# Moving DMA issues to ScalarE's queue, and the ends of one stage, in a hybrid-attention step

## The chip, the cores and the metric

The kernel runs on one core of a Trainium2 chip. The metric is device time in microseconds (us) of one launch. A core has engines that run their own instruction streams and meet through semaphores: TensorE (PE, with PEld for its weight loads), VectorE (DVE), ScalarE (ACT), GpSimd (POOL) and SyncE (SP), which here does nothing but issue transfers. SPq and ACTq are the queues of transfers issued by SP and by ACT; all of them move data by the core's 16 DMA engines.

## The reference, cut to what matters

```python
h = _rms(x) * (1 + scale) + shift
z = h @ w_in        # q_a, k_a, v_a, gate_a, q_b, k_b, v_b, f_b, gate_b, m_a, m_b
logf = log_sigmoid(f_b + b_f)
# branch a: 4 heads, two maps each, 64 wide: softmax of q.k/8 - slope*dist, causal; p0 - lam*p1, times v
# branch b: 8 heads of 64: softmax of q.k/8 + F_q - F_k, causal, F = cumsum(logf); times v
y = (sigmoid(m_a) * (o_a*silu(gate_a)) @ w_out_a + sigmoid(m_b) * (o_b*silu(gate_b)) @ w_out_b) @ w_o
out = x + gate_res * y
```

2048 prompt rows and 32 sample rows (whose old keys lie in paged caches), width 1024, one layer, float32. The sample rows also need `cache_b_logf`, gathered page by page.

## The kernel before

The program is a row of blocks; at the end of a block all engines meet, so the next one starts when the last of them is through. The change touches three that follow each other.

`forget` makes log-sigmoids and their running sums, and stores five results in DRAM (`logf_prompt`, `logf_sample`, `bias_col`, two halves of `bias_row`). SP issues these stores, behind loads that it issues ahead for the next block, and ends the block by waiting for them.

`gates_and_maxima`, the joint stage, does two things at once. The first is the last six chunks of 512 columns of `z` (gates, mixes): 54 *tiles*, (chunk c, row group j) with nine j to a chunk, of 24 matmuls each into one of two PSUM banks `z`; ACT copies a finished tile to `out` (`copy`, a ring of three) and SP stores it. A chunk's weights are eight pieces of 128 x 512 (`load_gate_w`), each 256 KB into one of two raw places, then split by DVE into a high and a low part (`split`). Within tile (c, j) DVE splits piece j-1 of chunk c+1, as its first work in that tile, and piece j is asked for. The second is a pre-pass over the 16 score maps for the softmax shifts: 384 *tasks* of up to 1024 columns. PE writes a task's scores into one of three slots (`score`), DVE takes the negated maximum (`top`), and for the first 192 tasks (branch a) ACT also takes the exponentials and their sum (`total`). PE may write task x once ACT's total of task x-3 is done. A plan puts the tasks between the gate matmuls: `due` says before which matmul, `upto[n]` how many tasks are emitted by the end of tile n; all are done TAIL tiles before the last. Then DVE and ACT turn the maxima and sums into shifts (`neg_max`), which go to DRAM and come back as rows of `qm`. SP also loads the first keys and queries of the next block here.

`attention_a` is branch a. Its first scores need `k2`, `km` (low key halves and two rows of ones), `q2`, `qm`; its first product with values needs the whole of `v_hi` and `v_lo`.

SP's order in a gate tile decides what follows below:

```python
for n, (c, j) in enumerate(tiles):      # before
    if n: store(n - 1)                  # waits for ACT's copy of tile n-1
    ...                                 # loads of later maps, 4 to 8 transfers when due
    if c + 1 < len(gw.chunks) and j < KD: load_gate_w(k, sp, c + 1, j)
```

Of the kernel before, what the change touches and what calls it, by code (L numbers as in the profile page):

```python
# [824 lines left out]
def forget(k):  # L825
# [4 lines left out]
    with ExitStack() as ctx:  # L830
# [19 lines left out]
        with nc.Block() as block:  # L850
# [10 lines left out]
            @block.sync  # L861
            def _(sp):
                sp.dma_start(bf[:], t["b_f"].to_broadcast([P, HB])).then_inc(loaded, 16)
                for kt in range(5):
                    load_gate_w(k, sp, 0, kt)
                for x in range(2):
                    load_max_q(k, sp, x)
                    load_max_k(k, sp, x)
                sp.wait_ge(logf_done, 1)
                sp.dma_start(t["logf_prompt"].rearrange("(t p) h -> p t h", p=P), k.logf[:, 0:TILES, :]).then_inc(stored, 16)  # L870
                sp.dma_start(t["logf_sample"], k.logf[0:SR, TILES, :]).then_inc(stored, 16)
                sp.wait_ge(bias_done, 2)
                sp.dma_start(k.bias_col.rearrange("u p t -> p u t"), bias_c[:]).then_inc(stored, 16)
                sp.wait_ge(lo_done, 1)
                for part, rows in ((HI, rows_hi), (LO, rows_lo)):
                    sp.dma_start(k.bias_row[part].rearrange("(g r) p -> r g p", g=2), rows[:].bitcast(F32)).then_inc(stored, 16)
                sp.wait_ge(stored, 80)

            @block.scalar
            def _(act):  # L880
                step = Tally(act_step)
                act.wait_ge(x_done, 1)

                step.inc(nc.scalar.activation(ab[:], x[:], ACT.Abs))
                step.wait(act)
                step.inc(nc.scalar.activation(ab[:], ab[:], ACT.Exp, scale=-1.0))
                step.wait(act)
                step.inc(nc.scalar.activation(ab[:], ab[:], ACT.Ln, bias=1.0))
                act.wait_ge(turned, 1)
                nc.scalar.activation(rows_hi[:], ps_t[:, :, 0:P], ACT.Copy).then_inc(hi_done, 1)  # L890

            @block.vector
# [50 lines left out]
def att_buffers(k, ctx):  # L943


    _, _, sem = tools(k, ctx, "map")
    sb = lambda name, shape, dt: ctx.enter_context(k.nc.sbuf_tensor(f"map_{name}", shape, dt, side="right"))
    a = Store()
    a.q2 = sb("q2", [P, 2, SEQ], F32R)
    a.qm = sb("qm", [P, 2, SEQ], F32R)  # L950
    a.k2 = [sb("k2_0", [P, 2, SEQ], F32R)]
    q2, qm, k2 = (x[:].rearrange("p m s -> p (m s)") for x in (a.q2, a.qm, a.k2[0]))
    a.max_q2, a.max_k2, a.max_qm = q2, k2, qm
    a.max_km = [x[:, 3 * 1024:4 * 1024] for x in (q2, qm, k2)]
    a.max_q, a.max_k = ([sem(f"max_{n}{s}") for s in range(3)] for n in "qk")
    a.q_in = [sem(f"q_in{g}") for g in range(TILES // GROUP)]
    a.k_in, a.v_in = [sem("k_in0"), sem("k_in1")], [sem("v_in0"), sem("v_in1")]
    k.att = a

# [18 lines left out]

def load_km(k, sp, h):

    a, b = k.att, h % 2
    unit = lambda ap: a_pair(ap.rearrange("a (b d) s -> (a b) d s", b=2))[h]
    sp.dma_start(a.km[b][0:DH].bitcast(F32), unit(k.k_lo)).then_inc(a.k_in[b], 16)
    sp.dma_start(a.bias[b][:], k.bias_col[h]).then_inc(a.k_in[b], 16)

# [73 lines left out]
def gates_and_maxima(k):  # L1059
# [32 lines left out]
    with ExitStack() as ctx:  # L1092
# [8 lines left out]
        stored = [sem(f"stored{i}") for i in range(R)]  # L1101
        pages_in, lf_in = sem("pages_in"), sem("lf_in")
        w_split, w_step, z_done, z_read = gw.split, sem("w_step"), sem("z_done"), sem("z_read")
# [4 lines left out]
        with nc.Block() as block:  # L1108
            @block.sync
            def _(sp):  # L1110
                ahead = 4
                for kt in range(5, KD):
                    load_gate_w(k, sp, 0, kt)

# [7 lines left out]
                for n, (c, j) in enumerate(tiles):  # L1122
                    if n:
                        store(n - 1)
                    while ahead < len(loads):
# [7 lines left out]
                        ahead += 1  # L1133
                    if c + 1 < len(gw.chunks) and j < KD:
                        load_gate_w(k, sp, c + 1, j)
                    if n == NZ - TAIL:
# [3 lines left out]
                        for g in range(TILES // GROUP):  # L1140
                            load_q(k, sp, 0, g, without_shift=True)
                    if n == NZ - 1:
                        sp.wait_ge(lo_done, 1)
                        for part in range(2):
                            sp.dma_start(k.neg_max[part].rearrange("(g r) p -> r g p", g=2), rows[part][:].bitcast(F32)).then_inc(shift_stored, 16)
                        sp.wait_ge(shift_stored, 32)
                        for g in range(TILES // GROUP):
                            load_q(k, sp, 0, g, shift_only=True)
# [4 lines left out]
            @block.gpsimd  # L1153
            def _(pool):
                cache_f = t["cache_b_logf"].rearrange("z n r h -> (z n) r h")
                pool.dma_start(k.pages[:], t["page_table"].rearrange("b n -> (b n)").unsqueeze(0)).then_inc(pages_in, 16)
                pool.wait_ge(pages_in, 16)
                with pool.Fori(0, NB) as b:
                    for g in range(NPG):
                        pg = pool.value_load(k.pages[0:1, ds(b * NPG + g, 1)], min_val=0, max_val=cache_f.shape[0] - 1)  # L1160
                        pool.dma_start(k.lf[:, g, ds(b, 1), :], cache_f[ds(pg, 1)].rearrange("n r h -> r n h")).then_inc(lf_in, 16)
                pool.wait_ge(lf_in, 16 * NB * NPG)

            @block.scalar
            def _(act):
# [7 lines left out]
                def total(x):  # L1173
# [4 lines left out]
                                         accum_out=sums[:, kh, u, qt:qt + 1]).then_inc(sum_done, 1)  # L1178

                x = 0  # L1180
                for n in range(NZ):
                    if n:
                        copy(n - 1)
                    while x < min(upto[n], NTA):
                        total(x)
                        x += 1
                    if n == NZ - TAIL:
                        act.wait_ge(over_done, 1)
                        nc.scalar.activation(over[:], over[:], ACT.Exp).then_inc(scaled, 1)
                        act.wait_ge(over_done, 2)  # L1190
                        nc.scalar.activation(logs[:], sums[:, 0, :, :], ACT.Ln).then_inc(log_done, 1)
                act.wait_ge(turned, 1)
                nc.scalar.activation(rows[HI][:], s_ps[:, 0, 0:2 * P].rearrange("p (g c) -> p g c", g=2), ACT.Copy).then_inc(hi_done, 1)
                copy(NZ - 1)

            @block.vector
            def _(dve):
# [24 lines left out]
                for n, (c, j) in enumerate(tiles):  # L1222
# [5 lines left out]
                    if n == NZ - TAIL:  # L1228
# [10 lines left out]
                        for kh in range(2):  # L1239
# [5 lines left out]
                        nc.vector.tensor_tensor(shift[:, 0:NA, :], shift[:, 0:NA, :], logs[:], ALU.subtract).then_inc(neg_done, 1)  # L1245
                dve.wait_ge(hi_done, 1)
                nc.vector.tensor_tensor(rows[LO][:], s_ps[:, 0, 0:2 * P].rearrange("p (g c) -> p g c", g=2),
                                        rows[HI][:].bitcast(F32), ALU.subtract).then_inc(lo_done, 1)

            @block.tensor  # L1250
            def _(pe):
# [31 lines left out]
                for n, (c, j) in enumerate(tiles):  # L1283
                    while x < NT_ and due[x] <= n * MM:
                        score(x)
                        x += 1
                    if n == NZ - 1:
                        pe.wait_ge(neg_done, 1)
# [18 lines left out]
def attention_a(k):  # L1307
# [16 lines left out]
    with ExitStack() as ctx:  # L1324
# [4 lines left out]
        a.bias = [sb(f"bias_{b}", [P, TILES]) for b in range(2)]  # L1329
        ones = sb("ones", [P, SEQ // 2])  # L1330
        pf = sb("pf", [P, PR, 2, 512])
# [6 lines left out]
        turned = ps("turned", [P, 2, GROUP, P])  # L1338
        ones_done, s_done, p_done, diff_done, hi_act, hi_dve, split_done, pv_done = (
            sem(n) for n in ("ones_done", "s_done", "p_done", "diff_done", "hi_act", "hi_dve", "split_done", "pv_done"))  # L1340
        acc_read, turned_done, o_done = sem("acc_read"), sem("turned_done"), sem("o_done")
        stored = [sem("stored0"), sem("stored1")]

        with nc.Block() as block:
            @block.sync
            def _(sp):
# [4 lines left out]

                load_km(k, sp, 0)
                load_v(k, sp, 0)
# [21 lines left out]
            @block.gpsimd  # L1375
            def _(pool):
                nc.gpsimd.memset(ones[:], 1.0).then_inc(ones_done, 1)

            @block.scalar
            def _(act):  # L1380
                act.wait_ge(ones_done, 1)
                for b in range(2):
                    for c in range(4):
                        last = nc.scalar.activation(a.km[b][DH:AUG, c // 2, (c % 2) * (SEQ // 2):(c % 2 + 1) * (SEQ // 2)], ones[DH:AUG, :], ACT.Copy)
                    last.then_inc(ones_done, 1)

                def cast(n):
# [77 lines left out]
            def _(pe):  # L1465
                pe.wait_ge(ones_done, 3)

                def scores(n):
# [3 lines left out]
                    if n % NH == 0:  # L1472
                        pe.wait_ge(a.k_in[h % 2], 64 * (h // 2 + 1))
                    if kt == 0:
# [962 lines left out]
```

## Time and profile before

| | us |
|---|---|
| median of three runs (lowest to highest) | 3127.65 (3127.55 to 3131.71) |
| profiled execution, its own time | 3134.33 |
| its span, first to last instruction | 3132.6 |
| `forget` | 1080 to 1106 |
| joint stage | 1106 to 1693 |
| of it, while totals run on ACT | 1106 to 1405 |
| `attention_a` | 1693 to about 2000 |

Times in the trace count from the span's start. TensorE is busy for 2786.9 us, 89% of the span, so what counts is where it idles or runs at a low clock. A row of the timeline gives start, duration, engine, source line, operation, destination <- sources, shape, and in brackets the idle time of that engine before it with the instruction that ended it.

### The profile page before, as it was taken

The numbers are of one execution on the slowest core, as the hardware profiler recorded it, in microseconds if no ns is written. First come the engines' busy times: TensorE is split into PE (matmuls) and PEld (weight loads), VectorE is DVE, ScalarE is ACT, GpSimd is POOL, SyncE is SP. The second block draws the span as 40 slices with busy tenths as digits, with TensorE's granted clock in tenths as the row PEclk, the third lists the DMA queues.
The fourth block names the chain that finished last, engine by engine and source line by source line (L and its number), as shares of the span: only waits on it lengthen the run. The fifth ranks groups of instructions, "written<-read, shape, count | busy, mean of one in ns | idle before, by whom it ended". The sixth has DMA issues, their size and how long they took to land. (4 is left out here: it accounts for less than half of the span.)

```text
span 3132.6 us, 37148 instructions
## 1 busy us (share of the span) xinstructions
PE 2786.9 (89%) x12679; PEld 2049.6 (65%) x12679; DVE 1667.9 (53%) x2904; ACT 1048.2 (33%) x1862; POOL 196.7 (6%) x177
## 2 busy tenths in 40 slices
PE   5699999967999789899996988699997888499999
PEld 1488888855777566667774766477775322388886
DVE  2422135644265366667772877588887222545553
ACT  0411122233122256650003777555554111322221
POOL 1000002210022220000000000000001000000100
PEclk9799999987999889999997999899999899699999
DMA  5332355434453354533327552435352541543431
GB/s 208 117 101 78 100 188 158 128 123 130 143 161 103 107 126 114 123 92 100 86 76 170 133 131 64 102 84 119 74 111 78 163 143 54 204 134 121 134 124 56
DMA packets 277141, 372.84 MB, mean 119 GB/s; under 512 B 78515, under 2 KB 169779, under 8 KB 269205
## 3 DMA queue, kind: packets, MB, share of 16 engines
q1 hardware_dynamic: 275898, 370.67, 42.2%
q8 instruction: 73, 1.20, 0.2%
q0 software_dynamic: 1056, 0.13, 0.1%
q14 instruction: 72, 0.59, 0.1%
q10 hardware_dynamic: 42, 0.25, 0.0%
HBM read 259.90 MB, written 111.07 MB: 118 GB/s over the span
## 5 line engine op out<-in xcount | busy, mean ns | idle before, releaser
L454 PE MATMUL proj_z<-proj_w_hi,h_hi 128*128 128x512 f32 (+1 forms) x1200 | 475.3, 396 | 0.0
L454 PE MATMUL proj_z<-proj_w_hi,h_lo 128*128 128x512 f32 (+1 forms) x1200 | 469.8, 392 | 0.0
L454 PE MATMUL proj_z<-proj_w_lo,h_hi 128*128 128x512 f32 (+1 forms) x1200 | 468.7, 391 | 0.0
L1213 DVE TENSOR_REDUCE max_neg_top<-max_s_ps 128x1 f32<-128x1024 f32 (+7 forms) x384 | 347.2, 912 | 137.1 <-PE max_s_ps L1278 90.3
L454 PEld LDWEIGHTS proj_z<-proj_w_hi,h_lo 128*128 128x128 f32 (+1 forms) x1200 | 221.4, 184 | 53.3
L454 PEld LDWEIGHTS proj_z<-proj_w_lo,h_hi 128*128 128x128 f32 (+1 forms) x1200 | 221.9, 185 | 50.4
L454 PEld LDWEIGHTS proj_z<-proj_w_hi,h_hi 128*128 128x128 f32 (+1 forms) x1200 | 221.6, 185 | 49.7
L1627 ACT ACTIVATE att_b_pf<-att_b_s_ps,att_b_bias 128x512 f32<-128x512 f32 (+1 forms) x320 | 194.1, 626 | 159.1 <-PE att_b_s_ps L1678 81.6
L1655 DVE TENSOR_TENSOR att_b_p_lo<-att_b_pf,att_b_p_hi 128x512 fp32r<-128x512 f32 (+1 forms) x320 | 196.0, 612 | 11.0
L1177 ACT ACTIVATE max_s_ps<-max_s_ps,max_neg_top 128x128 f32<-128x128 f32 (+2 forms) x192 | 161.5, 841 | 107.7 <-DVE max_neg_top L1213 107.0
L1408 ACT ACTIVATE att_a_pf<-att_a_s_ps,att_a_bias 128x512 f32<-128x512 f32 (+3 forms) x320 | 182.2, 631 | 40.2 <-PE att_a_s_ps L1481 22.7
L1302 PE MATMUL max_z<-gate_w_hi,h_lo 128*128 128x512 f32 (+1 forms) x432 | 178.6, 413 | 0.0
L1302 PE MATMUL max_z<-gate_w_hi,h_hi 128*128 128x512 f32 (+1 forms) x432 | 178.1, 412 | 0.0
L1302 PE MATMUL max_z<-gate_w_lo,h_hi 128*128 128x512 f32 (+1 forms) x432 | 177.9, 412 | 0.0
L581 POOL TENSOR_TENSOR proj_rstd<-proj_rstd,keep_neg_half 128x8 f32<-128x8 f32 (+1 forms) x68 | 111.5, 1639 | 833.9 <-DVE proj_rstd L755 833.9
L701 DVE CAST proj_w_hi<-proj_w_raw 128x512 fp32r<-128x512 f32 x144 | 60.7, 421 | 185.5 <-PE proj_z L454 175.3
L1273 PE MATMUL max_s_ps<-map_k,map_q 128*128 128x512 f32 (+2 forms) x320 | 124.6, 389 | 38.8 <-ACT max_s_ps L1177 24.2
L1653 DVE CAST att_b_p_hi<-att_b_pf 128x512 fp32r<-128x512 f32 (+1 forms) x320 | 122.0, 381 | 64.5 <-ACT att_b_pf L1627 63.1
L1425 DVE SCALAR_TENSOR_TENSOR att_a_pc<-att_a_pf,keep_neg_lam 128x512 f32<-128x512 f32 (+3 forms) x160 | 107.1, 670 | 80.6 <-ACT att_a_pf L1408 79.6
L1677 PE MATMUL att_b_s_ps<-att_b_q,att_b_k 128*128 128x512 f32 (+1 forms) x320 | 120.9, 378 | 25.8 <-DMA att_b_bias<-scratch_bias_col 25.8
L683 ACT ACTIVATE proj_z_sb<-proj_z 128x512 f32<-128x512 f32 (+1 forms) x68 | 40.7, 598 | 305.4 <-PE proj_z L454 305.4
L1710 PE MATMUL att_b_acc<-att_b_p_hi,att_b_v 128*128 128x512 f32 (+1 forms) x320 | 129.6, 405 | 9.3 <-DVE att_b_p_lo L1655 9.3
(326 smaller groups left out, 5313.3 us busy)
## 6 DMA issues: line engine op xcount, KB each, us to landing
proj_w_raw<-in_w_in SPq DMA_DIRECT2D x144, 256.0 KB, 3.6
mrg_mix<-scratch_mixes SPq DMA_DIRECT2D x16, 1024.0 KB, 4.8
ada_w<-in_w_ada SPq DMA_DIRECT2D x8, 1536.0 KB, 9.0
map_qm<-scratch_q_hi SPq DMA_DIRECT2D x48, 256.0 KB
gate_w_raw<-in_w_in SPq DMA_DIRECT2D x44, 256.0 KB, 4.1
map_k<-scratch_k_hi SPq DMA_DIRECT2D x37, 256.0 KB
norm_x_in<-in_x_prompt SPq DMA_DIRECT2D x4, 2048.0 KB, 10.1
scratch_mixes<-proj_out SPq DMA_DIRECT2D x32, 256.0 KB, 2.2
```

What stands on the lines that cost most here:

```text
L454: ins = nc.tensor.matmul(out, left(*lt), right(*rt), start=first and n == 0, stop=last and n == len(terms) - 1)
L581: nc.gpsimd.tensor_tensor(rstd[0:pn, :], rstd[0:pn, :], k.neg_half[0:pn, :], ALU.pow).then_inc(rstd_done, 1)
L1177: nc.scalar.activation(s, s, ACT.Exp, bias=neg_top[:, kh, u, qt:qt + 1], accum_out=sums[:, kh, u, qt:qt + 1]).then_inc(sum_done, 1)
L1213: nc.vector.tensor_reduce(neg_top[:, kh, u, qt:qt + 1], s_ps[:, x % SLOTS, 0:width[x]], AX.X, ALU.max, negate=True).then_inc(max_done, 1)
L1273: nc.tensor.matmul(o, q2, k2, start=True, stop=False)
L1302: last = nc.tensor.matmul(z[0:rows_of(j), n % 2, :], h_parts[hp][:, kt, rows_j], gw.parts[wp][:, c % 2, kt, :], start=m == 0, stop=m == MM ...
L1408: nc.scalar.activation(pf[:, n % PR, m, 0:w], s_ps[:, 2 * (n % 2) + m, 0:w], ACT.Exp, bias=a.bias[h % 2][:, col:col + 1]).then_inc(p_done, 1)
L1627: nc.scalar.activation(pf[:, n % PR, 0:w], s_ps[:, n % 4, 0:w], ACT.Exp, bias=bias[s][:, kt:kt + 1]).then_inc(p_done, 1)
L1653: step.inc(nc.vector.tensor_copy(parts[HI][:, n % PR, 0:w], pf[:, n % PR, 0:w]))
L1655: nc.vector.tensor_tensor(parts[LO][:, n % PR, 0:w], pf[:, n % PR, 0:w], parts[HI][:, n % PR, 0:w].bitcast(F32), ALU.subtract).then_inc(sp ...
L1677: nc.tensor.matmul(out, k2[s][:, ks], q2[s][:, qs], start=True, stop=False)
L1710: nc.tensor.matmul(out, v[s][:, kt, 0:P], p_hi, start=kt == 0, stop=False, skip_group_check=True)
```

## The change

Six edits. (1) The five stores of `forget` go from SP to ACT's queue. (2) All weight pieces of the joint stage are loaded by ACT's queue; in a tile ACT issues piece (c+1, j) after the copy of the tile before and after the totals of this tile. (3) TAIL goes from 3 to 6: the tasks are planned over 48 tiles, not 51. (4) The shifts' stores and loads go from SP to ACT, at tiles 50 and 51, and their transpose on PE from tile 53 to tile 49. (5) GpSimd's gather of `cache_b_logf` goes from the joint stage to `attention_a`. (6) The rows of ones in `km` come by four DMAs from a DRAM tensor that holds ones, instead of a GpSimd memset and eight ACT copies; the first `km` is loaded in two parts, and PE waits for the second part before its fifth step.

```diff
 forget: @block.sync
-                sp.wait_ge(logf_done, 1)
-                sp.dma_start(t["logf_prompt"]..., k.logf[:, 0:TILES, :]).then_inc(stored, 16)
...
-                sp.wait_ge(stored, 80)
 forget: @block.scalar
+                act.wait_ge(logf_done, 1)
+                act.dma_start(t["logf_prompt"]..., k.logf[:, 0:TILES, :]).then_inc(stored, 16)
+                act.dma_start(t["logf_sample"], k.logf[0:SR, TILES, :]).then_inc(stored, 16)
                 act.wait_ge(turned, 1)
                 nc.scalar.activation(rows_hi[:], ps_t[:, :, 0:P], ACT.Copy).then_inc(hi_done, 1)
+                act.wait_ge(bias_done, 2)
+                act.dma_start(k.bias_col..., bias_c[:]).then_inc(stored, 16)
+                act.wait_ge(lo_done, 1)
+                for part, rows in ((HI, rows_hi), (LO, rows_lo)):
+                    act.dma_start(k.bias_row[part]..., rows[:].bitcast(F32)).then_inc(stored, 16)
+                act.wait_ge(stored, 80)
 gates_and_maxima
-    HEAD, TAIL = 8, 3
+    HEAD, TAIL = 8, 6
 gates_and_maxima: @block.sync
-                for kt in range(5, KD):
-                    load_gate_w(k, sp, 0, kt)
...
-                    if c + 1 < len(gw.chunks) and j < KD:
-                        load_gate_w(k, sp, c + 1, j)
 gates_and_maxima: @block.scalar
+                for kt in range(5, KD):
+                    load_gate_w(k, act, 0, kt)
                 x = 0
-                for n in range(NZ):
+                for n, (c, j) in enumerate(tiles):
                     if n:
                         copy(n - 1)
                     while x < min(upto[n], NTA):
                         total(x)
                         x += 1
+                    if c + 1 < len(gw.chunks) and j < KD:
+                        load_gate_w(k, act, c + 1, j)
...
+                    if n == NZ - TAIL + 2:
+                        act.wait_ge(lo_done, 1)
+                        for part in range(2):
+                            act.dma_start(k.neg_max[part]..., rows[part][:].bitcast(F32)).then_inc(shift_stored, 16)
+                    if n == NZ - TAIL + 3:
+                        act.wait_ge(shift_stored, 32)
+                        for g in range(TILES // GROUP):
+                            load_q(k, act, 0, g, shift_only=True)
 attention_a: @block.sync
-                load_km(k, sp, 0)
+                for s in range(2):
+                    for m in range(2):
+                        sp.dma_start(a.km[s][DH:AUG, m, :].bitcast(F32), k.pick_rows[0:2]).then_inc(ones_in, 16)
+                load_km(k, sp, 0, first=True)
+                load_km(k, sp, 0, first=False)
                 load_v(k, sp, 0)
```

How the order of instructions changes, at three places. First ACT in the joint stage, where one gate tile ends and the next begins (tile 2 before, tile 4 after the change, whose plan puts the same tasks there). L1177 (L1158 after the change) is a total, L1171 (L1152) the copy of the finished tile. Before:

```order
L1177 ACTIVATE max_s_ps,max_sums<-max_s_ps,max_neg_top 128x896
L1177 ACTIVATE max_s_ps,max_sums<-max_s_ps,max_neg_top 128x1024 x5
L1171 ACTIVATE gate_out<-max_z 128x512
L1177 ACTIVATE max_s_ps,max_sums<-max_s_ps,max_neg_top 128x1024 x4
L1177 ACTIVATE max_s_ps,max_sums<-max_s_ps,max_neg_top 128x128
```

After, with L1026 the load of a weight piece:

```order
L1158 ACTIVATE max_s_ps,max_sums<-max_s_ps,max_neg_top 128x896
L1158 ACTIVATE max_s_ps,max_sums<-max_s_ps,max_neg_top 128x1024 x5
L1026 DMA gate_w_raw<-in_w_in 128x512
L1152 ACTIVATE gate_out<-max_z 128x512
L1158 ACTIVATE max_s_ps,max_sums<-max_s_ps,max_neg_top 128x1024 x4
L1158 ACTIVATE max_s_ps,max_sums<-max_s_ps,max_neg_top 128x128
```

A load now stands behind the last total of its tile and ahead of the copy that follows. Sixteen loads stand like this, in tiles 0 to 7 and 9 to 16; the later ones stand behind copies alone.

Second SP in the joint stage at the same kind of place before, the end of tile 0 and tile 1: L1120 stores a tile, L1022 loads a weight piece, the others load queries and keys of a later map.

```order
L1022 DMA gate_w_raw<-in_w_in 128x512
L1120 DMA scratch_gates<-gate_out 128x512
L1036 DMA map_q<-scratch_q_hi 64x1024
L1036 DMA map_q<-scratch_q_lo 64x1024
L1037 DMA map_qm<-scratch_pick_rows 6x1024
L1040 DMA map_qm<-scratch_q_hi 64x1024
L1051 DMA map_k_0<-scratch_k_hi 64x1024 x2
L1052 DMA map_q<-scratch_k_lo 64x1024
L1053 DMA map_q<-scratch_pos_rows 6x1024
L1022 DMA gate_w_raw<-in_w_in 128x512
```

After the change SP keeps all of these but the two L1022. Third ACT at the end of the joint stage, after the change; L1174 and L1176 are the exponential and logarithm of the shifts at tile 48, L1183 and L969 the shifts' stores and loads:

```order
L1174 ACTIVATE max_over<-max_over 128x128
L1176 ACT_TABLE_LOAD
L1176 ACTIVATE max_logs<-max_sums 128x128
L1152 ACTIVATE gate_out<-max_z 128x512
L1179 ACTIVATE max_rows_hi<-max_s_ps 128x256
L1152 ACTIVATE gate_out<-max_z 128x512
L1183 DMA scratch_neg_max<-max_rows_hi 128x2x128
L1183 DMA scratch_neg_max<-max_rows_lo 128x2x128
L1152 ACTIVATE gate_out<-max_z 128x512
L969 DMA map_qm<-scratch_neg_max 2x2x512 x4
L1152 ACTIVATE gate_out<-max_z 128x512 x2
L1152 ACTIVATE gate_out<-max_z 32x512
```

Before, two copies stood between L1191 (the logarithm) and L1193 (`rows_hi`), one behind it, and no DMA on ACT.

## Rows read from the trace of the kernel before

**Rows 1.** Engines' busy time and instructions, granted clock, DMA share, GB/s: joint stage.
```profile
1106.00:1405.00 299.00, 273.80 (x1237) 208.03 (x1237) 198.16 (x244) 190.90 (x404) 17.91 (x33) 0.93 0.48 113
1405.00:1656.00 251.00, 251.00 (x1189) 187.60 (x1189) 194.73 (x236) 18.56 (x31) 0.00 (x0) 1.00 0.32 85
```

**Rows 2.** Waits, 1100 to 1660: total us, times, longest.
```profile
PE max_s_ps L1273 <- ACT max_s_ps L1177: 24.2, 18, 5.2
DVE gate_w_hi L1206 <- DMA gate_w_raw<-in_w_in: 18.4, 6, 5.8
```

**Rows 3.** Timeline at three places of the joint stage.
```profile
1206.36 0.43 DVE L1206 CAST gate_w_hi<-gate_w_raw 128x512 fp32r<-128x512 f32 x1 [4.61 <-DMA gate_w_raw<-in_w_in]
...
1208.26 0.79 PE L1273 MATMUL max_s_ps<-map_k,map_q 128*128 128x512 f32 x1 [4.00 <-ACT max_s_ps L1177]
...
1282.16 0.43 DVE L1206 CAST gate_w_hi<-gate_w_raw 128x512 fp32r<-128x512 f32 x1 [5.82 <-DMA gate_w_raw<-in_w_in]
...
1284.06 0.79 PE L1273 MATMUL max_s_ps<-map_k,map_q 128*128 128x512 f32 x1 [5.22 <-ACT max_s_ps L1177]
...
1359.97 0.80 PE L1273 MATMUL max_s_ps<-map_k,map_q 128*128 128x512 f32 x1 [4.36 <-ACT max_s_ps L1177]
```

**Rows 4.** Slices of 2 us after the first of them: PE busy, granted clock, DMA share, GB/s.
```profile
1208.00:1210.00 2.00, 1.74 (x5) 0.53 1.02 197
1210.00:1212.00 2.00, 2.00 (x8) 0.50 0.40 78
...
1214.00:1216.00 2.00, 2.00 (x10) 0.77 0.00 0
```

**Rows 5.** Timeline at the end of an ordinary tile, DVE, ACT and SPq.
```profile
1159.78 1.23 DVE L1213 TENSOR_REDUCE max_neg_top<-max_s_ps 128x1 f32<-128x1024 f32 x1 [0.42 <-PE max_s_ps L1274]
...
1161.04 1.09 ACT L1177 ACTIVATE max_s_ps<-max_s_ps,max_neg_top 128x1024 f32<-128x1024 f32 x1 [0.44 <-DVE max_neg_top L1213]
1161.28 0.43 DVE L1206 CAST gate_w_hi<-gate_w_raw 128x512 fp32r<-128x512 f32 x1 [0.27 <-DMA gate_w_raw<-in_w_in]
...
1165.36 0.58 SPq L1022 DMA_DIRECT2D gate_w_raw<-in_w_in  x1
```

**Rows 6.** Weight loads from issue to landing: 1500 to 1600 (median); all 44.
```profile
gate_w_raw<-in_w_in SPq DMA_DIRECT2D x11, 256.0 KB, 3.5
...
DMA to landing us min/median/max: 2.7/4.1/8.9
```

**Rows 7.** End of forget: timeline, and one store's us to landing.
```profile
1091.81 0.42 DVE L922 TENSOR_TENSOR forget_rows_lo<-forget_ps_t,forget_rows_hi 128x256 fp32r<-128x256 f32 x1 [0.94 <-ACT forget_rows_hi L890]
...
1093.83 7.60 SPq L871 DMA_DIRECT2D out_logf_sample<-keep_logf  x1
...
1102.84 0.47 SPq L876 DMA_DIRECT2D scratch_bias_row<-forget_rows_lo  x1
...
1106.03 0.45 PE L1273 MATMUL max_s_ps<-map_k,map_q 128*128 128x128 f32 x1 [14.68 <-PEq L850]
...
scratch_bias_row<-forget_rows_lo SPq DMA_DIRECT2D x1, 128.0 KB, 2.6
```

**Rows 8.** Timeline at the end of the joint stage, SPq and ACT.
```profile
1661.14 1.32 SPq L976 DMA_DIRECT2D map_k<-scratch_k_hi  x2
...
1677.02 0.59 ACT L1171 ACTIVATE gate_out<-max_z 32x512 f32<-32x512 f32 x1 [4.88 <-PE max_z L1302]
...
1690.29 1.21 SPq L968 DMA_DIRECT2D map_qm<-scratch_neg_max  x4
1691.54 0.34 SPq L1120 DMA_DIRECT2D scratch_mixes<-gate_out  x1
```

**Rows 9.** Timeline at the start of attention_a.
```profile
1693.66 0.61 SPq L983 DMA_DIRECT2D att_a_km<-scratch_k_lo  x1
...
1702.37 0.80 PE L1480 MATMUL att_a_s_ps<-map_q,map_k 128*128 128x512 f32 x1 [25.39 <-ACT att_a_km L1384]
...
1712.10 0.80 PE L1511 MATMUL att_a_acc<-att_a_p_hi,att_a_v_hi 128*128 128x512 f32 x1 [3.07 <-DMA att_a_v_lo<-scratch_v_lo]
```

More of the change, by code:

```diff
@@ L1141, in _ @@
                             load_q(k, sp, 0, g, without_shift=True)
[L1142 to L1148, printed above, removed]
                 store(NZ - 1)
@@ L1151, in _ @@
                     sp.wait_ge(stored[s], 16 * len(range(s, NZ, R)))
[L1153 to L1162, printed above, removed]
             @block.scalar
@@ L1191, in _ @@
                         nc.scalar.activation(logs[:], sums[:, 0, :, :], ACT.Ln).then_inc(log_done, 1)
-                act.wait_ge(turned, 1)
-                nc.scalar.activation(rows[HI][:], s_ps[:, 0, 0:2 * P].rearrange("p (g c) -> p g c", g=2), ACT.Copy).then_inc(hi_done, 1)
+                    if n == NZ - TAIL + 1:
+                        act.wait_ge(turned, 1)
+                        nc.scalar.activation(rows[HI][:], s_ps[:, 0, 0:2 * P].rearrange("p (g c) -> p g c", g=2), ACT.Copy).then_inc(hi_done, 1)
+                    if n == NZ - TAIL + 2:
+                        act.wait_ge(lo_done, 1)
+                        for part in range(2):
+                            act.dma_start(k.neg_max[part].rearrange("(g r) p -> r g p", g=2), rows[part][:].bitcast(F32)).then_inc(shift_stored, 16)
+                    if n == NZ - TAIL + 3:
+                        act.wait_ge(shift_stored, 32)
+                        for g in range(TILES // GROUP):
+                            load_q(k, act, 0, g, shift_only=True)
                 copy(NZ - 1)
@@ L1286, in _ @@
                         x += 1
-                    if n == NZ - 1:
+                    if n == NZ - TAIL + 1:
                         pe.wait_ge(neg_done, 1)
@@ L1376, in _ @@
             def _(pool):
-                nc.gpsimd.memset(ones[:], 1.0).then_inc(ones_done, 1)
+                cache_f = t["cache_b_logf"].rearrange("z n r h -> (z n) r h")
+                pool.dma_start(k.pages[:], t["page_table"].rearrange("b n -> (b n)").unsqueeze(0)).then_inc(pages_in, 16)
+                pool.wait_ge(pages_in, 16)
+                with pool.Fori(0, NB) as b:
+                    for g in range(NPG):
+                        pg = pool.value_load(k.pages[0:1, ds(b * NPG + g, 1)], min_val=0, max_val=cache_f.shape[0] - 1)
+                        pool.dma_start(k.lf[:, g, ds(b, 1), :], cache_f[ds(pg, 1)].rearrange("n r h -> r n h")).then_inc(lf_in, 16)
+                pool.wait_ge(lf_in, 16 * NB * NPG)
             @block.scalar
             def _(act):
[L1381 to L1385, printed above, removed]
                 def cast(n):
@@ L1465, in _ @@
             def _(pe):
-                pe.wait_ge(ones_done, 3)
+                pe.wait_ge(ones_in, 64)
                 def scores(n):
```

38 lines of the change are left out of this document (20 added, 18 removed).

## The prediction

> **What bounds the kernel now.** I read the busy time by stretches first. While totals run (1106 to 1405) TensorE is busy for 273.8 of 299 us at a mean clock of 0.93, DVE for 198 and ACT for 191; from 1405 to 1656 it is busy all the time at full clock [rows 1]. So in the joint stage TensorE is the bound, and only its waits and its low clock can be won or lost. The list of waits then says who ends them: PE waits for ACT's totals, 24.2 us in 18 pieces, and DVE waits for weight pieces, 18.4 us in 6 [rows 2]. The timeline joins the two: three times a weight piece is late, DVE stands still (4.61 and 5.82 us in two of them), no maxima come, ACT has no totals to take, no slot comes free, and PE idles for 4.00, 5.22 and 4.36 us, 13.6 in all [rows 3]. PE loses 0.6 us less than DVE, which is what three slots cover. After the idle time the granted clock is at its lower level, 1.2 GHz: from 1208 on slices read 0.53, 0.50 and then 0.77, the one left out like its neighbour [rows 4]. While PE is busy there it loses 0.47 x 1.74 + 0.5 x 2 + 0.5 x 2 + 0.23 x 2 = 3.3 us.
>
> Two seams stand beside this. At the end of `forget` PE idles 14.7 us until SP's stores have landed [rows 7]. At the end of the joint stage PE is done at about 1677 and starts again at 1702.37 after 25.4 us [rows 8, 9].
>
> **The change part by part.** The sum is made against the profiled execution's own 3134.3 us, which lies 6.7 us above the median.
>
> *Weights by ACT's queue* is the part that decides. Before, SP asks for a piece soon after the copy of the tile before: in the ordinary tile the load is issued at 1165.36, some 3 us into the tile, and DVE needs it at that tile's end [rows 5]. After, the load stands behind the last total of the tile, and DVE wants the piece right after its last maximum of the same tile. That total cannot start before that maximum is done. So DVE must wait each time for one total, one issue and one landing. In the ordinary tile: DVE's last maximum ends at 1159.78 + 1.23 = 1161.01, ACT's total runs from 1161.04 to 1162.13, while DVE turned to its split at 1161.28 [rows 5]. The load would have gone out at about 1162.2, and it takes 3.5 us to land where few others fly [rows 6]. DVE's wait is then 0.03 + 1.1 + 0.1 + 3.5 = 4.7 us, and PE's 4.7 - 0.6 = 4.1; I take 4.0 for totals of fewer columns. Sixteen loads stand behind totals: 16 x 4.0 = 64 us. Bounds: no trace here shows a DMA issued from ACT behind an exponential. If the issue does not wait for the exponential's end and the load lands in the least time of 2.7 [rows 6], DVE waits 2.8 and PE 2.2: 35 us. With the median of all 44 loads, 4.1, PE waits 4.7: 75 us.
>
> The low clock comes with it. An idle time of 4.00 us cost 3.3 us of work [rows 3, 4]; I let 13 of 16 be followed by it, since some will be shorter: 43 us. Bounds: none, 0; all, 53.
>
> Against it stand the three late pieces of before, which no longer exist as such: 13.6 us of idle time and 3 x 3.3 = 9.9 of low clock, together -23.5. That ACT's first three loads wait for splits puts its first totals behind three issues of up to 0.58 [rows 5]: +1 (0 to 2).
>
> *Forget's results by ACT's queue.* SP's second store is stuck for 7.60 us behind its loads, and the last store is issued at 1102.84 and lands 2.6 later; PE starts at 1106.03 [rows 7]. On ACT the last store can follow DVE's `rows_lo`, done at 1092.23: with two issues of 0.5 and 2.6 to land, 1095.8, so the block could end some 9 us sooner. If the same 7.60 hits the small store on ACT's queue, ACT is late by about as much, and half of it is left; if the loads' traffic has to drain first, nothing. I take -5 (-9 to 0). The Trainium skill (DMA: Bandwidth & Descriptors, Issuing engines are not separate DMA queues) speaks against it: transfers started by several engines interleave on the same DMA engines, and only the issuing engine's time is saved. By that rule the term is near 0 and the sum 5 us higher; in this trace SP alone issues here, so it cannot tell.
>
> *TAIL 6 and the shifts.* From 1405 to 1656 PE has no idle time to lose [rows 1], and the same matmuls in another order cost it nothing: 0. At the end, the first loads for the next block go out at 1661.14 and everything behind them, shifts included, has landed at 1690.29, 29.15 us later, while the last copy starts at 1677.02, three tiles (5.6 us each) after the loads' tile began [rows 8]. Starting them three tiles sooner puts all of it under the six last tiles, 33.6 us. The block then ends after the last copy (0.6) and the last store, 1691.54 to 1693.66, that is 2.8 us after PE instead of 16.6: -13.8. What is late next: the store of tile 48 lies behind those loads in SP's queue and frees the ring place that the copy of tile 51 needs, at 1.0 + 29.1 = 30.1 us after tile 48 begins; PE needs that copy at 5 x 5.6 = 28. PE waits 2.5 (0 to 2.7 with the copy's 0.6). Together -11.3 (-13.8 to -11.0).
>
> *Ones by DMA, `km` in parts.* PE's first scores wait for the ones, 8.7 us after the block's start; but its first product with values waits last for `v_lo`, at 18.4 us, 3.07 beyond everything else [rows 9]. An earlier first score only lengthens that wait. The values' loads stand behind five more issues of up to 0.61: +0.8 (0 to 3).
>
> *GpSimd's gather*: its queue meets nothing that PE waits for, and `attention_a` covers it with some 300 us; nobody reads it before `sample`. 0; without that cover it would be its 17.9 us of GpSimd's time [rows 1].
>
> Sum: 64 + 43 - 23.5 + 1 - 5 - 11.3 + 0.8 = +69. From 3134.3 that is 3203, and against the median 3127.65 + 69 = 3197 us.
>
> **The rivals.** *The cheap wait*: the load is issued while the exponential still runs and the clock mostly holds: 35 + 10 for low clock (three cases) and the rest as above, +7: 3135; with either one alone 3155 to 3175. For it: nothing in these rows excludes the early issue. Against it: the idle time of 4.00 us was followed by the low clock [rows 3, 4].
>
> *The slack absorbs it*, the rival on the other side. DVE is busy for only 198 of 299 us [rows 1], and if the slots and this slack hid the wait, only the wins would be left: -23.5 + 1 - 5 - 11.3 + 0.8 = -38, 3090 us. It decides where DVE's wait stays below the 0.6 us that the slots cover, as the wait of 0.27 did [rows 5]. Against it: the landing alone takes 2.7, and DVE's idle time comes in pieces like 0.42 between tasks that PE paces, not at the tile's end.
>
> *Worse*: the loads of maps on SP's queue slow the pieces, as the worst landing of 8.9 shows [rows 6]. If five of sixteen land 5 us later: +25 and their clock, 3225 to 3240.
>
> *The seams do not shorten*, because transfers bind them: 11.3 and 5 are lost from the sum, 3213, inside the likeliest range.
>
> **How the numbers follow.** Likeliest, sixteen waits of about 4 us with most of the low clock, 3175 to 3225: 0.62. The cheap wait in its forms, 3125 to 3175: 0.20. Slack absorbs it, below 3121: 0.09. Worse than 3225: 0.09. For 8 times in 10 the range is 3140 to 3225, which drops the two outer cases and the cheapest form of the wait. A change of 0.2% (6.3 us) is about what a measurement of this kernel can tell from none. Faster 0.09, same 0.03, slower 0.88.
>
> **What would show it.** In the changed trace: sixteen waits of DVE for `gate_w_raw` of 4 to 5 us each in tiles 1 to 8 and 10 to 17, the landing of each load just ahead of the split; as many PE waits for ACT's totals; a granted clock below 0.9 up to the last total, which comes 60 to 80 us later; no such wait after it. First PE row of the joint stage about 5 us earlier after the end of `forget`'s matmuls; some 3 us from the last copy to the first load of `attention_a`; the first product with values still 18 us behind that. Wrong would be: DVE's waits below 1 us (then the kernel is faster), a full clock between the waits (then some 43 us less), or the last loads of the joint stage holding ACT's copies for more than a tile (then more).

## The result, and the profile after

The changed kernel takes 3168.49 us (median of 4 runs, 3164.37 to 3173.75) against 3127.6 for the kernel before (3124.77 to 3131.71): a ratio of 1.0122, 95% interval 1.0104 to 1.0141, 41 us slower. 3197 was predicted, with a range of 3140 to 3225. The profiled execution took 3164.37 us with a span of 3162.5, that is 29.9 more than the span of before; the other 11 us between the two differences are scatter (that of before lay 6.7 above its median, that of after 4.1 below).

First the windows of the changed kernel, the first to the last total and from there to the end of the last matmul (columns as in [rows 1]).
```profile
1106.39:1437.04 330.65, 280.59 (x1199) 210.31 (x1199) 196.08 (x242) 188.37 (x402) 0.00 (x0) 0.90 0.40 101
1437.04:1722.29 285.25, 282.42 (x1315) 209.25 (x1315) 197.12 (x247) 23.66 (x42) 0.00 (x0) 0.99 0.37 99
```
While totals run, TensorE now stands still for 50.1 us (330.65 - 280.59), where it was 25.2 before [rows 1], and its clock is 0.90, not 0.93. The list of waits, 1080 to 1800, names them (total us, times, longest):
```profile
PE max_s_ps L1267 <- ACT max_s_ps L1158: 49.4, 31, 4.2
DVE gate_w_hi L1200 <- DMA gate_w_raw<-in_w_in: 46.5, 16, 3.1
ACT gate_out L1152 <- DMA scratch_mixes<-gate_out: 12.7, 2, 12.5
ACT forget_rows_hi L884 <- issue: 10.0, 1, 10.0
```
Sixteen waits of DVE for weight pieces, as predicted, but of 2.9 us each and not 4.7. One of them in the timeline (start, us, engine; in brackets the idle time before and what ended it):
```profile
1171.53 1.09 ACT L1158 ACTIVATE max_s_ps<-max_s_ps,max_neg_top 128x1024 f32<-128x1024 f32 x1 [0.42 <-DVE max_neg_top L1207]
1171.54 0.34 ACTq L1026 DMA_DIRECT2D gate_w_raw<-in_w_in  x1
...
1174.63 0.43 DVE L1200 CAST gate_w_hi<-gate_w_raw 128x512 fp32r<-128x512 f32 x1 [3.14 <-DMA gate_w_raw<-in_w_in]
...
1178.21 0.38 PE L1267 MATMUL max_s_ps<-map_k,map_q 128*128 128x256 f32 x1 [3.53 <-ACT max_s_ps L1158]
```
The load that stands behind the last total of the tile is issued 0.01 us after that total has *started*; it does not wait for the 1.09 us to end. Fifteen of the sixteen go out like this, and one before its total starts (the last section shows it). What is left is the landing alone, a median of 2.9 us by the list of DMA issues, 1106 to 1436:
```profile
gate_w_raw<-in_w_in ACTq DMA_DIRECT2D x18, 256.0 KB, 2.9
```
Behind this idle time comes the lower clock, as slices of 2 us at the same place show (columns as above; the granted clock is the third number from the end): 0.50 is 1.2 GHz.
```profile
1178.00:1180.00 2.00, 1.53 (x6) 1.01 (x6) 0.67 (x3) 2.00 (x8) 0.00 (x0) 0.73 0.35 94
1180.00:1182.00 2.00, 2.00 (x8) 1.23 (x7) 0.56 (x1) 0.76 (x3) 0.00 (x0) 0.50 0.00 0
...
1184.00:1186.00 2.00, 2.00 (x8) 1.66 (x7) 0.82 (x1) 0.83 (x2) 0.00 (x0) 0.56 0.00 0
1186.00:1188.00 2.00, 2.00 (x12) 1.57 (x12) 0.97 (x2) 0.71 (x2) 0.00 (x0) 1.00 0.00 0
```
The seams, in the timeline: the end of `forget` (answers to [rows 7]), the first score after ACT's first loads, the end of the joint stage [rows 8] and the start of `attention_a` [rows 9].
```profile
1076.59 0.63 PE L800 MATMUL proj_ps_t<-keep_ident,proj_out 32*128 32x32 f32 x4 [4.75 <-DVE proj_out L770]
...
1089.01 8.80 ACTq L882 DMA_DIRECT2D out_logf_sample<-keep_logf  x1
1097.86 0.38 ACT L884 ACTIVATE forget_rows_hi<-forget_ps_t 128x256 fp32r<-128x256 f32 x1 [9.97 <-issue]
...
1098.73 4.02 ACTq L889 DMA_DIRECT2D scratch_bias_row<-forget_rows_hi  x1
1102.78 0.49 ACTq L889 DMA_DIRECT2D scratch_bias_row<-forget_rows_lo  x1
...
1106.39 0.44 PE L1267 MATMUL max_s_ps<-map_k,map_q 128*128 128x128 f32 x1 [14.39 <-PEq L850]
...
1112.25 0.80 PE L1267 MATMUL max_s_ps<-map_k,map_q 128*128 128x512 f32 x1 [3.52 <-ACT max_s_ps L1158]
...
1715.17 0.64 PE L1296 MATMUL max_z<-gate_w_hi,h_hi 128*32 128x512 f32 x1 [2.66 <-ACT gate_out L1152]
...
1722.33 0.59 ACT L1152 ACTIVATE gate_out<-max_z 32x512 f32<-32x512 f32 x1 [6.45 <-PE max_z L1296]
1725.09 1.14 SPq L1348 DMA_DIRECT2D att_a_km<-scratch_pick_rows  x4
...
1730.69 0.76 PE L1483 MATMUL att_a_s_ps<-map_q,map_k 128*128 128x512 f32 x1 [8.40 <-DMA att_a_km<-scratch_k_lo]
...
1745.88 0.79 PE L1514 MATMUL att_a_acc<-att_a_p_hi,att_a_v_hi 128*128 128x512 f32 x1 [8.56 <-DMA att_a_v_lo<-scratch_v_lo]
```
The small store is stuck on ACT's queue as it was on SP's (8.80 us, before 7.60). On ACT it holds up `rows_hi` too, which stands behind it, and the store of `rows_hi` is then stuck for another 4.02 us. The last store goes out at 1102.78, before at 1102.84 [rows 7], so `forget` ends hardly sooner. The joint stage's end is as predicted: the block follows the last copy's start by 2.76 us where it was 16.6, and PE pays 2.66 for tile 48's store, for which ACT's copy of tile 51 waits 12.5 us. The first score of `attention_a` comes 5.6 us after the block's start (8.7 before), the first product 20.8 (18.4 before).

### The profile page after: what moved, and what is told of

Its sections match the earlier page's. It is cut to its first block and busy times, and to the rows that moved or that the text cites. A ratio compares the mean times of both kernels' runs of the same rounds, so it can differ in the third digit from the quotient of the medians.

```text
span 3162.5 us, 37145 instructions
## 1 busy us (share of the span) xinstructions
PE 2805.0 (89%) x12679; PEld 2060.2 (65%) x12679; DVE 1665.9 (53%) x2904; ACT 1037.2 (33%) x1854; POOL 195.6 (6%) x176
## 5 line engine op out<-in xcount | busy, mean ns | idle before, releaser
L1158 ACT ACTIVATE max_s_ps<-max_s_ps,max_neg_top 128x128 f32<-128x128 f32 (+2 forms) x192 | 160.9, 838 | 138.2 <-DVE max_neg_top L1207 138.1
```

Of the source, the lines that this page charges most:

```text
L1158: nc.scalar.activation(s, s, ACT.Exp, bias=neg_top[:, kh, u, qt:qt + 1], accum_out=sums[:, kh, u, qt:qt + 1]).then_inc(sum_done, 1)
```

## The experiments

All ratios are to the kernel before, timed on the same chip in the same series (medians 3130.5 to 3132.6).

**Weights back on SP** (e1_w_on_sp), the rest of the change kept:
```diff
-                        load_gate_w(k, act, c + 1, j)   # in ACT's loop
+                        load_gate_w(k, sp, c + 1, j)    # in SP's loop, behind the maps' loads
```


> The changed kernel with the 42 loads of gate weights in the joint stage back on SP's queue, at the places of the kernel before; all other edits stay. Theory (the waits): the loss sits in the loads that stand behind totals. Then DVE has no wait of about 2.9 us per tile any more, PE's waits for ACT's totals fall from 49.4 us to about 24, the mean clock while totals run returns to 0.93 or 0.94, and what is left are the seams: -1 (forget), -11 (end of the joint stage), +2.4 (start of attention_a), so 3127.6 - 10 = about 3118 us (3112 to 3124). Rival A (the spread of the pre-pass over 48 tiles costs PE time of its own, or the seams' gains are not real): 3128 to 3140. Rival B (the loss sits elsewhere, not in the weights): 3160 or more.

Measured: 3113.43 us, ratio 0.9937 (0.9921 to 0.9953). Window to the last total, and the waits for totals:
```profile
1107.62:1386.43 278.81, 261.69 (x1199) 198.24 (x1199) 196.15 (x242) 188.95 (x402) 0.00 (x0) 0.96 0.50 119
```
```profile
PE max_s_ps L1267 <- ACT max_s_ps L1162: 16.4, 20, 2.3
DVE gate_w_hi L1200 <- DMA gate_w_raw<-in_w_in: 8.1, 4, 3.2
```
With the same 1199 matmuls, the weights on ACT's queue cost 330.65 - 278.81 = 51.8 us: idle time 50.1 - 17.1 = 32.9, and 280.59 - 261.69 = 18.9 of busy time at the lower clock. That settles where the loss is. But here PE waits less than in the kernel before (24.2, longest 5.2 [rows 2]): the three long stops are gone though the weights are where they were, and four shorter waits of DVE are left.

**Wait for the total's end before the load** (e2_wait_total):
```diff
+                        act.wait_ge(sum_done, x)
                         load_gate_w(k, act, c + 1, j)
```


> The changed kernel, where ACT waits for the last total's end before it issues a weight load. Theory (the issue goes out while the exponential still runs, which is why DVE waits 2.9 us and not the 4.7 that the prediction summed): each of sixteen loads leaves about 1.1 us later, DVE waits about 4.0 to 4.2 us, PE some 1.1 us more each time: 16 x 1.1 = 18 us and some more low clock (0 to 25), so 3168.5 + 18 to 43 = 3186 to 3211 us. Rival A (the size of the landing, not the moment of the issue, made the difference): no change, 3165 to 3172, DVE's waits stay at 2.9. Rival B (the low clock was already as bad as it gets after each wait): only the 18 us, 3184 to 3190.

Measured: 3195.1 us, ratio 1.0200 (1.0183 to 1.0218). One wait in the timeline:
```profile
1218.63 1.09 ACT L1158 ACTIVATE max_s_ps<-max_s_ps,max_neg_top 128x1024 f32<-128x1024 f32 x1 [0.43 <-DVE max_neg_top L1209]
1219.64 0.19 ACT L1158 ACTIVATION_READ_ACCUMULATOR max_s_ps<-max_s_ps,max_neg_top 128x1 f32 x1
1219.87 0.33 ACTq L1026 DMA_DIRECT2D gate_w_raw<-in_w_in  x1
...
1223.05 0.43 DVE L1202 CAST gate_w_hi<-gate_w_raw 128x512 fp32r<-128x512 f32 x1 [4.45 <-DMA gate_w_raw<-in_w_in]
```
This is the case that the prediction priced: issue 1.24 us after the total's start, sixteen waits of DVE of 4.2 us (66.6 in the list of waits), and 3195, beside the 3197 predicted. That they meet is partly chance: the waits are 4.2 and not the 4.7 summed, and other terms were off too. The moment of the issue is worth about 25 us.

**Load one tile earlier** (e3_tile_early), still on ACT's queue:
```diff
                     if n:
                         copy(n - 1)
+                        # tile j asks for piece j + 1 (0 and 1 where j is 0)
+                        load_gate_w(k, act, c + 1, kt)
                     while x < min(upto[n], NTA):
                         total(x)
-                    load_gate_w(k, act, c + 1, j)
+                    if n == 0:      # the very first tile: pieces 0 and 1, behind its totals
+                        load_gate_w(k, act, 1, kt)
```


> The changed kernel, where ACT issues each weight load right behind its copy of the tile before and for one tile further ahead (both halves of the raw buffer in use), so that the load has a whole tile to land. Theory (only the place of the load on ACT's queue costs, not the queue): no DVE wait for weight pieces over 0.5 us, no late pieces like the three of the kernel before (23.5 us with their clock), seams as in the changed kernel: 3127.6 - 23.5 - 10 = about 3094 us (3088 to 3112). Rival A (ACT's queue itself is the cost: issues of 0.3 to 0.6 us and waits for splits in front of totals): 3120 to 3150. Rival B (the late pieces were no loss, other waits take their place): 3112 to 3122, like the loads on SP.

Measured: 3109.59 us, ratio 0.9931 (0.9916 to 0.9945). Of DVE's waits for weights two are left, 3.6 us together, where none over 0.5 us was expected. The longer one, 3.35 us, is for the load of the first tile, the one that this edit leaves behind totals. So the place on the queue costs, not the queue. The 3094 was wrong: it took off the three late pieces, which another edit had removed already.

**And the first three loads on SP** (e5_early3):
```diff
-                    load_gate_w(k, act, 0, kt)          # ahead of ACT's first totals
+                    load_gate_w(k, sp, 0, kt)
```


> As the run with loads one tile early on ACT's queue, but the first three loads of the joint stage back on SP's. Theory: in that run ACT issued them ahead of its first totals and PE stood still for 3.52 us at 1111.6 with the low clock round it; that piece goes, 3 to 5 us faster than that run's ratio of 0.9931: 3109.6 - 4 = about 3105 us (3102 to 3108), ratio about 0.9918. Rival (PE is at its low clock there anyway, or DVE's splits bind): no change, 0.993.

Measured: 3106.59 us, ratio 0.9917 (0.9903 to 0.9931). The size expected; the intervals overlap, but PE's 3.52 us piece is gone in the trace.

**Weights on ACT's queue alone** (e4_w_only), in the kernel before (the edit of the change, nothing else).

> The kernel before with one edit: the 42 loads of gate weights on ACT's queue behind the totals, as in the change. Theory (this edit alone is the loss, and the seams give about 10 us back): DVE waits about 2.9 us sixteen times, PE's waits for totals about 49 us, clock 0.90 while totals run: 3127.6 + 42 = about 3170 us, with bounds of 3163 to 3180 (the prediction's terms 64 + 43 - 23.5 + 1 would give 3212). Rival (part of the loss comes from the denser pre-pass of the change or from its seams): 3145 to 3160.

Measured: 3169.34 us, ratio 1.0127 (1.0107 to 1.0147): the whole loss, and within its uncertainty the time of the whole change. So the same edit costs 38 us here and 55 in the change (3168.5 against 3113.4), and the rest of the change gives 18 us with the weights on SP and 1 with them on ACT. The next run explains most of that. Window to the last total:
```profile
1106.02:1438.09 332.07, 284.85 (x1234) 213.02 (x1234) 197.67 (x244) 189.68 (x404) 17.90 (x33) 0.91 0.42 102
```

**The pre-pass over 48 tiles and the shifts on ACT's queue alone** (e6_tail_only):
```diff
-    HEAD, TAIL = 8, 3
+    HEAD, TAIL = 8, 6
```
(and the shifts' stores and loads moved from SP to ACT, and their transpose to tile 49, as in the change)

> The kernel before with one edit: the pre-pass spread over 48 tiles and the shifts on ACT's queue; weights on SP. Theory 1 (this edit took the late weight pieces away in the run with the weights back on SP, because the maps' loads now fall elsewhere against the weights): about -12 while totals run, -11 at the joint stage's end, so 3131 - 23 = 3108 us (3105 to 3114), no DVE wait for a weight piece above 1.5 us. Theory 2 (the late pieces went with another edit, the gather or forget's stores, and this one gives its end alone): 3131 - 11 = 3120 us, three DVE waits of 4 to 6 us as before. Rival (the denser pre-pass costs PE time): 3125 or more.

Measured: 3109.31 us, ratio 0.9927 (0.9914 to 0.9941). Window to the last total, and DVE's waits:
```profile
1106.23:1385.37 279.14, 261.37 (x1199) 197.83 (x1199) 196.18 (x242) 189.01 (x402) 18.07 (x33) 0.96 0.50 120
```
```profile
DVE gate_w_hi L1208 <- DMA gate_w_raw<-in_w_in: 8.8, 4, 3.1
```
Before, this stretch took 299.00 us with 38 more matmuls [rows 1]; at an estimated 251.00 / 1189 = 0.211 us each that is 291.0, so 11.9 us were won here, by an edit that I had put at 0. The weights are on SP's queue in both, with the same median to landing (4.1 us). GpSimd still gathers in this stretch, so the gather is not the cause. The expectation named another reason, that the maps' loads now fall elsewhere against the weights. The rows speak against it. Each of the three late pieces of before is issued behind twelve loads of maps, and so are the four here; one of each, before (the piece of 1206.36 [rows 3]) and here:
```profile
1191.38 0.34 SPq L1120 DMA_DIRECT2D scratch_gates<-gate_out  x1
...
1198.59 0.59 SPq L1022 DMA_DIRECT2D gate_w_raw<-in_w_in  x1
```
```profile
1316.23 0.34 SPq L1120 DMA_DIRECT2D scratch_gates<-gate_out  x1
...
1323.57 0.36 SPq L1022 DMA_DIRECT2D gate_w_raw<-in_w_in  x1
...
1330.86 0.43 DVE L1208 CAST gate_w_hi<-gate_w_raw 128x512 fp32r<-128x512 f32 x1 [3.13 <-DMA gate_w_raw<-in_w_in]
```
From the tile's store on SP to DVE's split of the piece it is 15.0 us in the first and 14.6 in the second, so the piece is hardly sooner. But DVE asks for it after 10.4 us in the first and after 11.5 in the second (10.4 to 10.5 in the three of before, 11.5 to 14.0 in the four here). A tile of the denser plan holds more tasks, which would make it so; that this is the reason is argued, not shown.

Both edits, this one and the weights' move, take the late pieces away, and together they can do so only once: 12 of the 17 us. Most of the other 5 are waits that are dearer in the denser plan: to the last total PE stands still for 50.1 us in the change and for 47.2 with the weights' move alone.

**Forget's stores, rows first and without the wait at its end** (e7_forget_late; its buffers stay; SP waits for these stores in tile 1 and stores both logf in tile 36), on e5_early3:
```diff
-                act.dma_start(t["logf_prompt"]..., k.logf[:, 0:TILES, :]).then_inc(stored, 16)
-                act.dma_start(t["logf_sample"], ...).then_inc(stored, 16)
...
-                act.wait_ge(stored, 80)
```


> The run e5_early3 with forget's stores changed: rows first, then the bias columns, all on ACT without waiting for them at forget's end (SP waits in tile 1 of the joint stage, their buffers stay), and the two logf stores by SP in tile 36. Theory (the forget seam is bound by stores stuck behind the first one's many small pieces, 8.8 us on ACT's queue as it was 7.6 on SP's, so moving them from SP to ACT gave only 1 us): PE's first score comes about 20 us after the last transpose of the projection instead of 30, 8 to 11 us faster than e5_early3: about 3095 us. Rival (the loads' traffic binds: PE's first maps land no sooner): 0 to 3 us faster, PE waits for map loads instead.

Measured: 3096.39 us, ratio 0.9889 (0.9874 to 0.9904). The end of `forget` in the timeline:
```profile
1074.63 0.63 PE L800 MATMUL proj_ps_t<-keep_ident,proj_out 32*128 32x32 f32 x4 [4.75 <-DVE proj_out L770]
...
1091.70 0.44 ACTq L883 DMA_DIRECT2D scratch_bias_row<-gate_f_rows_hi  x1
...
1096.08 0.44 PE L1274 MATMUL max_s_ps<-map_k,map_q 128*128 128x128 f32 x1 [5.28 <-DMA map_q<-scratch_pos_rows]
```
PE begins 21.5 us after the projection's last transposes, where the change has 29.8; now it waits for the maps. The run changed the order of the stores, moved two of them away *and* took the wait at the end out; it does not part the three.

**Values of the first head in two parts** (e8_v_first), on the same base:
```diff
                 load_km(k, sp, 0, first=True)
+                load_v(k, sp, 0, first=True)       # tiles 0 to 3
                 load_km(k, sp, 0, first=False)
-                load_v(k, sp, 0)
+                load_v(k, sp, 0, first=False)      # tiles 4 to 15
```


> The run e5_early3 with the values of the first head in two parts, the first four tiles ahead of the rest of the key maps. Theory (attention_a's first product waits for the last byte of v_lo, 17 us after its issue, because that transfer stands behind and beside others; the first scores' earlier start in the change only lengthened this wait): first product with values about 10 us after the block's start instead of 20, and 4 to 8 us faster than e5_early3: about 3099 us. Rival (the sum of bytes binds, so the fifth step waits for the rest until as late as before): 0 to 2 us faster.

Measured: 3099.72 us, ratio 0.9891 (0.9876 to 0.9906). The first product:
```profile
1670.97 1.14 SPq L1353 DMA_DIRECT2D att_a_km<-scratch_pick_rows  x4
...
1683.29 0.78 PE L1524 MATMUL att_a_acc<-att_a_p_hi,att_a_v_hi 128*128 128x512 f32 x1
```
12.3 us after the block's start and without a wait for values: the place of the values in the row of loads bound this seam. That they go out sooner and that their first part is smaller were not tried apart.

**Both in one kernel** (e9_best).

> The runs e7_forget_late and e8_v_first in one kernel. Theory (the two seams are apart and add up): e5_early3 at 0.9917, minus 0.0028 (forget) minus 0.0026 (values), so ratio 0.986, about 3089 us (3084 to 3094); first score about 21 us after the last transpose of the projection, first product with values about 12 us after attention_a's block begins. Rival (a later wait swallows one of them): 3095 or more.

Measured: 3091.14 us, ratio 0.9875 (0.9859 to 0.9892): they add up, short of the sum by less than the interval.

**And the loads for the next block spread over tiles 48 to 51** (e10_best_spread):
```diff
                         load_k2(k, sp, 0)
-                        for g in range(TILES // GROUP):
-                            load_q(k, sp, 0, g, without_shift=True)
+                    for g in {1: (0, 1), 2: (2,), 3: (3,)}.get(n - (NZ - TAIL), ()):
+                        load_q(k, sp, 0, g, without_shift=True)
```


> The run e9_best, and the loads for the next block spread over four tiles (keys in tile 48, queries in 49, 50 and 51 by one or two groups), so that the store of tile 48 does not stand behind all of them. Theory (the 2.7 us that PE waits at the joint stage's end for the copy of the last tile come from that store, as the prediction had it): PE's wait goes, 2 to 3 us faster than e9_best, ratio about 0.985. Rival (the copy waits for traffic, not for the place in the queue; or the loads are then late for the next block): no change or some us slower.

Measured: 3089.13 us, ratio 0.9864 (0.9848 to 0.9881), 41 us under the kernel before. The copy of tile 51, the third last, waits no longer 12 us for the store of tile 48 but 6.53, put down to ACT's own loads of the shifts just ahead of it. PE does not wait for a copy any more:
```profile
1641.65 1.21 ACTq L964 DMA_DIRECT2D map_qm<-scratch_neg_max  x4
...
1642.97 0.60 ACT L1158 ACTIVATE gate_out<-max_z 128x512 f32<-128x512 f32 x1 [6.53 <-issue]
...
1646.96 0.60 ACT L1158 ACTIVATE gate_out<-max_z 128x512 f32<-128x512 f32 x1 [3.40 <-PE max_z L1304]
```
So that wait came from the loads around the store. Whether its place behind them in SP's queue counts or the traffic is not parted: in the change the store of tile 48 goes out at 1696.78, 6 us after its copy, and lands 17.7 us later, where 3.1 is the median of these stores from 1600 on. The gain in time, 2 us, is within the interval of the run before; in the traces the stretch from the last total to the last matmul falls from 284.8 to 280.9 us.

## Why the prediction was right, and where it was off

The mechanism was right: the loss is the sixteen loads behind totals. The time came out in a case that had 0.20, the cheap wait "with either one alone, 3155 to 3175", and not in the likeliest; the range holds it only because its lower end reaches into that case. The terms, predicted and measured (by the differences between runs; where the trace of the change alone reads otherwise, that stands beside it):

- **The waits**: 64, measured 29.4. Of the 32.9 us of idle time against the run with the weights on SP, 3.5 belong to ACT's first three loads; the rest is 1.8 for each of the sixteen. In the trace of the change the sixteen stops of PE are 38.3 us together, 2.4 each, but the run with the weights on SP has shorter stops of its own. The step that failed is "the load would have gone out at about 1162.2", after the total's end. It goes out at the total's start, and it lands a little sooner than the 3.5 us summed, so DVE waits 2.9 and not 4.7. The lower bound of 35 for this term was that case; I chose the other end without a row that excluded this one.
- **The low clock**: 43, measured 18.9. The prediction let 13 stops cost 3.3 each. In slices of 0.5 us the low clock follows ten of the sixteen, five times at a cost of 1.7 us and five times at 2.8 to 3.4, 24 us in all; the run with the weights on SP loses some 5 us to it at other places, which the change does not. The length of a stop does not order them, as two show, each with the 8 us from its end (PE busy, granted clock, DMA share, GB/s):
```profile
1232.82 0.45 PE L1267 MATMUL max_s_ps<-map_k,map_q 128*128 128x384 f32 x1 [3.85 <-ACT max_s_ps L1158]
...
1337.46 0.30 PE L1267 MATMUL max_s_ps<-map_k,map_q 128*128 128x128 f32 x1 [2.11 <-ACT max_s_ps L1158]
```
```profile
1232.82:1240.82 8.00, 8.00 (x33) 0.79 0.07 14
1337.46:1345.46 8.00, 7.47 (x25) 0.62 0.07 17
```
The shorter stop costs more, so a price of 3.3 for each could not be right. What decides it is open.
- **ACT's first three loads**: +1, measured 3.5.
- **The three late pieces**: -23.5, measured -11.9. They went, and would have gone by edits (3) and (4) alone; waits of DVE of up to 3.1 us stay there. What the three cost before was sized well: 13.6 of idle time and, in slices of 0.5 us, 8.9 of low clock.
- **Forget**: -5, measured -1.1: from the projection's last transposes to the first score it is 29.8 us, before 30.85 (1075.18 to 1106.03). That is no gain: the runs e1, e3 and e5 have the same `forget` and take 30.25, 30.6 and 31.9. The case was among those weighed, "if the same 7.60 hits the small store on ACT's queue", but with half of the gain left. The prediction let the last store follow `rows_lo`, "done at 1092.23"; but `rows_lo` needs ACT's `rows_hi`, which now stands behind the stuck store and starts at 1097.86. The rule of the Trainium skill (DMA: Bandwidth & Descriptors, Issuing engines are not separate DMA queues) had this term near 0, and the trace agrees in size. That it is the DMA engines' interleaving is not shown by it: e7 frees 8 of the 30 us by order, place and wait of these stores, and does not part them from their traffic.
- **The joint stage's end**: -13.8 + 2.5, measured -13.9 + 2.7 (1722.29 to 1725.09 is 2.8 us from PE's end, before 16.7). The prediction read 1690.29 [rows 8] as the landing of the shifts; it is the moment when their loads go out, which did not change the term.
- **`attention_a`**: +0.8, measured +2.4 (20.8 against 18.4), inside its bound of 3.

29.4 + 18.9 + 3.5 - 11.9 - 1.1 - 11.2 + 2.4 = +30.0, against 29.9 between the two spans. That it meets so well is partly chance, as three more differences nearly cancel. From the last total to the last matmul there are some 3 us more, half of them low clock behind the wait of 2.66. The projection's last transposes come 1.4 later, and from the first product to the end it is 3.9 less; these two are not assigned.

The rival that slack absorbs the wait is refuted: with each of DVE's waits of 2.9 us PE stands still for 2.4, which is 1.8 more than with the weights on SP. At the joint stage's end the seam does shorten, by 11, so that rival falls there; in `forget` nothing is won. Nor did the maps' loads slow the pieces: the longest of the sixteen waits is 3.1 us.

## What to carry to other kernels

A load belongs where its buffer comes free, not where its engine has time: the same loads cost 52 us behind the totals and one tile earlier, on the same queue, nothing that these runs can tell. When two edits take away the same wait, their gains don't add; ask of each one alone what it leaves. A wait that ends a seam (a store at a block's end, the last byte of a large transfer) asks first for what stands ahead of it: in `forget` another queue won nothing, and another order, with two stores moved away and no wait at the end, won 8 us.

## What the runs showed of the hardware that was not expected

- A DMA that stands behind an ACTIVATE in ACT's order of instructions does not wait for it. Fifteen of the sixteen loads go out within 0.01 us of the start of the last total ahead of them (1171.53 and 1171.54). In tile 3 ACT was late with its totals, and there the load goes out ahead of two of them:
```profile
1191.11 0.42 DVE L1207 TENSOR_REDUCE max_neg_top<-max_s_ps 128x1 f32<-128x256 f32 x1 [0.18 <-PE max_s_ps L1272]
1191.57 0.33 ACTq L1026 DMA_DIRECT2D gate_w_raw<-in_w_in  x1
...
1192.21 0.45 ACT L1158 ACTIVATE max_s_ps<-max_s_ps,max_neg_top 128x256 f32<-128x256 f32 x1
```
  It leaves 0.04 us after DVE's last maximum of the tile (1191.53) and 0.64 us before the total of that maximum starts. So what held these loads is ACT's wait for the maximum, which stands ahead of the total, and not the total. With a wait for the total's result the load goes out 1.24 us after the start of one of 1.09 us (e2).
- The store behind that of `logf_prompt` (2048 pieces of 32 bytes by the code) is stuck for 8.80 us on ACT's queue, on which nothing else was issued in the 28 us before, and for 7.60 on SP's, which held the loads. So loads ahead of both on the same queue are not needed for it. That the first store's own pieces hold the second up is what is left to think of, beside the traffic on the same DMA engines, which was not tried.
